# Three edits in a two-block transformer kernel: who rounds the bucket table, how the second and third weight units are split, and when the SSD state is added

### Which function is being tuned?

```python
# first block: the opening
h = rms_norm(x, norm_mix[0])                      # (512, 1024)
b_gate, c_gate, u = split(h @ a_w_in, 3)          # 12 weight units of 256 columns: "conv_in"
x = x + (b_gate * conv3(c_gate * u)) @ a_w_out
# bias tables, used by both attentions: rel_bias[t5_bucket(dist)]
#   in the kernel: table = rel^T (16 heads) x one_hot(bucket)  (34 x 2221)
# second block: SSD, per chunk c of tokens and group of 8 heads
y_diag = (C B^T * L) @ xdt                        # within the chunk
y_off  = (C @ prev_state) * exp(cs)               # from the state before the chunk
y      = y_diag + y_off + d_skip * x
```

### What was edited?

Three edits. First, the rounding of the one-hot bucket table (34 x 2221) goes from GpSimd, where it ran as soon as the table had landed, to ScalarE, behind the copy of the spread norm; the semaphore counts follow. Second, the second unit is split in two halves of 1024 columns, and TensorE starts it on the first half; the root of the norm stands ahead of the third unit's split on ScalarE; and the sums over partitions stand at the eighth feature tile of the second unit's first half, not the sixth, the spread at the sixth of its second, not the fifth. Third, in the SSD rounds the addition of the state's part (`yoff`) to Y is done in the next round, behind that round's `turned`, except for the last chunk of a group; `y_done` is signalled before the addition.

```diff
--- before.py
+++ after.py
@@ -526,10 +526,9 @@
             pool.dma_start(consts[:, :, :], io["consts"]).then_inc(consts_loaded, 16)
             pool.wait_ge(consts_loaded, 16)
             pool.wait_ge(tab_inputs, 48)
-            nc.gpsimd.tensor_tensor(bucketr[:, :], buckets[:, :], ones[0:REL2, 0:1].to_broadcast([REL2, TAB]), ALU.mult).then_inc(tab_inputs, 1)
             for n, (r, rows) in enumerate(((rel, REL), (rel2, REL2))):
                 nc.gpsimd.tensor_tensor(relp[0:rows, n, 0, :], r[:, :], ones[0:rows, 0:HEADS], ALU.mult).then_inc(tab_inputs, 1)
-                pool.wait_ge(tab_inputs, 48 + 2 * n + 2)
+                pool.wait_ge(tab_inputs, 48 + 2 * n + 1)
                 nc.gpsimd.tensor_tensor(relp[0:rows, n, 1, :], r[:, :], relp[0:rows, n, 0, :].bitcast(F32), ALU.subtract).then_inc(tab_inputs, 1)
             stage_keys(0)
             pool.wait_ge(q_lo, KT)
@@ -687,11 +686,15 @@
                     act.wait_ge(sq_add, k - 2)
                 nc.scalar.activation(sq[:, k % 2, N_META:] if k else acc[:, N_META:], X[:, k, N_META:], ACT.Square).then_inc(sq_done, 1)
                 if k == 1:
-                    split_high(1, 0)
-            next_unit("conv_in", 0)
+                    act.wait_ge(landed[1], 16)
+                    nc.scalar.activation(whi[:, 1, 0:UCOLS // 2], raw[:, 1, 0:UCOLS // 2], ACT.Copy).then_inc(front_hi, 1)
+                    nc.scalar.activation(whi[:, 1, UCOLS // 2:UCOLS], raw[:, 1, UCOLS // 2:UCOLS], ACT.Copy).then_inc(hi_done, 1)
             act.wait_ge(vecs_loaded, 16)
             norm_root(0)
+            next_unit("conv_in", 0)
             norm_spread(0)
+            act.wait_ge(tab_inputs, 48)
+            nc.scalar.activation(bucketr[:, :], buckets[:, :], ACT.Copy).then_inc(front_hi, 1)
 
             def copy_table(n):
                 a, b = TAB_CUTS[n]
@@ -1070,11 +1073,14 @@
 
         @block.tensor
         def _(pe):
-            def unit(layer, c, rhs, m_tiles=2, k_tiles=KT, turn=0, turn_m=2, ready=None, free=None, beside={}, read=None):
+            def unit(layer, c, rhs, m_tiles=2, k_tiles=KT, turn=0, turn_m=2, ready=None, free=None, beside={}, read=None, halved=False):
 
 
                 s = (U0[layer] + c) % 2
-                pe.wait_ge(lo_done, turn + (U0[layer] + c + 1))
+                if halved:
+                    pe.wait_ge(front_lo, 2)
+                else:
+                    pe.wait_ge(lo_done, turn + (U0[layer] + c + 1))
 
                 if layer != "conv_in" or c > 1:
                     pe.wait_ge(mt_free, turn * turn_m + (T0[layer] + turn_m * c - turn_m) if free is None else free)
@@ -1159,7 +1165,8 @@
                                 mm.then_inc(mt_full, 1)
 
             def table_product(n):
-                pe.wait_ge(tab_inputs, 48 + 5)
+                pe.wait_ge(tab_inputs, 48 + 4)
+                pe.wait_ge(front_hi, 3)
                 if n >= 3:
                     pe.wait_ge(tab_copied, n - 2)
                 a, b = TAB_CUTS[n]
@@ -1177,7 +1184,7 @@
             for n in range(12):
                 nc.tensor.matmul(ps[:, 4, :], Glo[:, 0, 0:P], Glo[:, 0, :], start=True, stop=True)
             first_unit()
-            unit("conv_in", 1, H1, beside={(0, 5): first_sum, (1, 4): lambda: norm_spread(0)})
+            unit("conv_in", 1, H1, beside={(0, KT // 2): lambda: pe.wait_ge(lo_done, 2), (0, 7): first_sum, (1, 5): lambda: norm_spread(0)}, halved=True)
             for c in range(2, 12):
                 tables = {}
                 if c in (2, 3):
@@ -1874,7 +1881,10 @@
                     dve.wait_ge(sq_add, k - 1)
                 nc.vector.tensor_tensor(acc[:, N_META:], acc[:, N_META:], sq[:, k % 2, N_META:], ALU.add).then_inc(sq_add, 1)
                 if k == 1:
-                    split_low("conv_in", -1)
+                    dve.wait_ge(front_hi, 2)
+                    nc.vector.tensor_tensor(wlo[:, 1, 0:UCOLS // 2], raw[:, 1, 0:UCOLS // 2], whi[:, 1, 0:UCOLS // 2].bitcast(F32), ALU.subtract).then_inc(front_lo, 1)
+                    dve.wait_ge(hi_done, 2)
+                    split_low("conv_in", -1, part=1)
             dve.wait_ge(consts_loaded, 16)
             norm_scale(0)
             split_low("conv_in", 0)
@@ -2301,17 +2311,21 @@
                     for j in range(SSD_HPG // 2):
                         y = Y[:, 4 * gg + j, at:at + w]
                         last = nc.vector.scalar_tensor_tensor(y, y, skip_vec(4 * gg + j), ps[:, 6, j * P:j * P + w], ALU.mult, ALU.add)
+                    last.then_inc(y_done, 1)
+
+                def state_added(gg, c):
+
+                    at, w = CHUNKS[c]
                     if c:
-                        own.mark(last)
+                        dve.wait_ge(y_done, i * 10 + (gg * NC + c + 1))
                         own.wait()
                         y = Y[:, 4 * gg:4 * gg + 4, at:at + w]
-                        last = nc.vector.tensor_tensor(y, y, yoff[:, :, :], ALU.add)
-                    last.then_inc(y_done, 1)
+                        own.mark(nc.vector.tensor_tensor(y, y, yoff[:, :, :], ALU.add))
 
                 def gated(q):
                     dve.wait_ge(z_silu, i * 8 + (q + 1))
                     if q % 4 == 0:
-                        dve.wait_ge(y_done, i * 10 + 5 * (q // 4 + 1))
+                        own.wait()
                     nc.vector.tensor_tensor(Y[:, q, CUT:], Y[:, q, CUT:], late(stg[:, q % 2, :]), ALU.mult).then_inc(z_new, 1)
 
                 def add_square(q):
@@ -2345,6 +2359,8 @@
                         group_variance(0)
                     if r in SCAN_AT:
                         turned(*SCAN_AT[r])
+                    if r - 1 in SCAN_AT and SCAN_AT[r - 1][1] < NC - 1:
+                        state_added(*SCAN_AT[r - 1])
                     if r not in (0, 20) and i + r != 1:
                         evacuate(r - 1)
                     if r in SCAN_AT:
@@ -2361,6 +2377,8 @@
                         convolve(r - 1)
                     if r in SCAN_AT:
                         scanned(*SCAN_AT[r])
+                        if SCAN_AT[r][1] == NC - 1:
+                            state_added(*SCAN_AT[r])
                     if r == 18:
                         split_low("half", 8, i * 14)
                     if 12 < r < 20:
```

### What does the profiler show before the change?

How to read it: one execution, slowest core, us unless ns; L and a number is a source line. 1 busy time by engine, 2 the same in 40 slices (tenths; PEclk the granted TensorE clock), 3 DMA queues, 4 the chain that set the end, 5 groups by cost and what they waited for, 6 DMA issues and landing times.

```text
span 2425.6 us, 36432 instructions
## 1 busy us (share of the span) xinstructions
PE 2393.7 (99%) x14879; PEld 2113.2 (87%) x14879; DVE 1534.5 (63%) x2811; ACT 866.9 (36%) x1356; POOL 105.0 (4%) x120
## 2 busy tenths in 40 slices
PE   8999999999999999999999999999999999999998
PEld 6788888888889988888889899989999999998997
DVE  6556344355569955445358977887666656883784
ACT  4123122233445633122144772674333333212212
POOL 1000000000022000000001210210100000000000
PEclk9999999999999999999999999999999999999999
DMA  4236224324342112222322532542212222223223
GB/s 155 103 91 143 103 87 137 124 88 132 112 132 62 53 51 89 87 104 86 102 88 95 126 96 88 123 105 88 89 68 76 76 88 88 87 100 126 87 99 109
DMA packets 67625, 239.17 MB, mean 99 GB/s; under 512 B 22482, under 2 KB 33170, under 8 KB 43634
## 3 DMA queue, kind: packets, MB, share of 16 engines
q1 hardware_dynamic: 31044, 200.14, 23.4%
q0 software_dynamic: 5952, 18.44, 4.0%
q10 hardware_dynamic: 30496, 18.73, 3.4%
HBM read 228.41 MB, written 10.09 MB: 98 GB/s over the span
## 4 chain that ended last, share of the span: by engine, by line
PE 87%; DVE 9%; issue 2%; ACT 1%; DMA 1%; DVEq 0%; SPq 0%; ACTq 0%
PE ps L1093 43%; PE ps L1414 23%; PE ps L1698 5%; PE ps L1525 3%; PE ps L1356 3%; PE ps L1259 1%; PE ps L1337 1%; DVE wlo L1746 1%; PE ps L1627 1%; PE ps L1218 1%; PE ps L1601 1%; DVE Y L2303 1%; DVE Y L2244 1%; DVE L L2277 1%; DVE Y L2308 0%
## 5 line engine op out<-in xcount | busy, mean ns | idle before, releaser
L588 ACT ACTIVATE whi<-raw 128x2048 fp32r<-128x2048 f32 (+2 forms) x186 | 347.7, 1869 | 860.8 <-PE ps L1093 454.5
L1746 DVE TENSOR_TENSOR wlo<-raw,whi 128x2048 fp32r<-128x2048 f32 (+3 forms) x210 | 418.2, 1991 | 72.2 <-ACT whi L588 71.9
L1093 PE MATMUL ps<-parts,whi 128*128 128x512 f32 x1328 | 421.0, 398 | 0.9 <-DVE wlo L1746 0.9
L1414 PE MATMUL ps<-parts,whi 128*128 128x258 f32 (+1 forms) x2400 | 403.1, 290 | 1.2 <-issue 0.8
L1414 PEld LDWEIGHTS ps<-parts,whi 128*128 128x128 f32 x2400 | 331.2, 189 | 11.4 <-issue 10.0
L1093 PEld LDWEIGHTS ps<-parts,whi 128*128 128x128 f32 x1328 | 249.6, 189 | 63.8 <-issue 3.7
L1093 PE MATMUL ps<-parts,wlo 128*128 128x512 f32 x664 | 263.4, 397 | 0.0
L1414 PE MATMUL ps<-parts,wlo 128*128 128x258 f32 (+1 forms) x1200 | 242.5, 284 | 0.0
L1093 PE MATMUL ps<-Mhi,whi 128*128 128x512 f32 x512 | 203.0, 396 | 0.0
L1093 PE MATMUL ps<-Mlo,whi 128*128 128x512 f32 x512 | 203.0, 396 | 0.0
L1093 PE MATMUL ps<-Mhi,wlo 128*128 128x512 f32 x512 | 203.0, 396 | 0.0
(11 more groups left out here) (418 smaller groups left out, 3955.1 us busy)
## 6 DMA issues: line engine op xcount, KB each, us to landing
raw<-in_stream SPq DMA_DIRECT2D x186, 1024.0 KB, 4.8
csb<-sums_d POOLq DMA_DIRECT2D x16, 512.0 KB, 5.9
bands<-scratch ACTq DMA_DIRECT2D x7, 1024.0 KB
near<-bands ACTq DMA_DIRECT2D x16, 256.0 KB, 2.8
csf<-sums_d POOLq DMA_DIRECT2D x32, 128.0 KB, 6.0
tabs<-bands ACTq DMA_DIRECT2D x8, 418.0 KB, 4.3
X<-in_x SPq DMA_DIRECT2D x4, 512.0 KB, 7.1
Q_odd<-parts POOLq DMA_DIRECT2D x8, 256.0 KB, 5.1
```

Of the source, the lines that this page charges most:

```text
L588: nc.scalar.activation(whi[:, s, 0:cols], raw[:, s, 0:cols], ACT.Copy).then_inc(hi_done, 1)
L1093: mm = nc.tensor.matmul(out, w[:, s, at], x(k), start=k + j == 0, stop=k == k_tiles - 1 and j == 2)
L1414: mm = nc.tensor.matmul(ps[:, 2 * par + h, 0:w], wt[:, s, at], x[:, k, a + h * w:a + (h + 1) * w], start=k + j == 0, stop=k == k_tiles - 1 ...
L1746: low = nc.vector.tensor_tensor(wlo[:, s, a:b], raw[:, s, a:b], whi[:, s, a:b].bitcast(F32), ALU.subtract)
```

### What were the times without the change?

| what | value |
|---|---|
| median of 3 runs | 2425.54 us (2423.2 to 2428.19) |
| the profiled execution | 2427.37 us, span 2425.6 us |
| TensorE matmul busy | 2393.7 us (99%) |
| VectorE busy | 1534.5 us (63%) |
| ScalarE busy | 866.9 us (36%) |
| GpSimd busy | 105.0 us (4%) |
| chain that ended last | TensorE 87%, VectorE 9%, issue 2% |

### What was predicted before the run?

TensorE was taken to bound the kernel nearly everywhere. The opening's 5.4 + 2.2 - 0.6 = 7.0 us and 2 us from the SSD rounds made 9 us: 2425.5 - 9 = 2416.5 us, range 2412 to 2420.5.

### Did it help?

New time over old: 0.9972, so close to no change.

| kernel | median of 20 runs | lowest to highest |
|---|---|---|
| before | 2424.53 us | 2421.54 to 2433.34 us |
| after | 2417.52 us | 2416.17 to 2426.62 us |

The ratio is 0.9972, with a 95% interval of 0.9960 to 0.9983: the change gains 0.28%, 7.0 us between the medians. The forecast was 2416.5 us, in a range of 2412 to 2420.5. Neither set of runs is one group. After, 14 of 20 runs lie between 2416.2 and 2418.3 us, one at 2420.7 and five between 2425.9 and 2426.6. Before, ten lie between 2421.5 and 2423.5, six between 2425.5 and 2428.2, four above 2431.

A forecast was written before the change was run, and what follows sets the result against it.

The forecast's parts named there:

- Blocking by GpSimd: Opening: GpSimd's 3.88 us bucket-table rounding and VectorE's last addition of squares block each other; six additions take 8.29 us, not 4.1.
- The sum for the opening: From the opening to the third unit: 5.4 + 2.2 - 0.6 = 7.0 us gained, lasting to the end.
- 5.4 us of waits: Opening: TensorE's waits for the second unit's low part (0.85 us) and the last sum of squares (4.56 us) both go.
- 2.2 us of clock: First 40 us: TensorE's granted clock averages 0.91 after idling; 2.2 us of matmul and sum time come back.
- a new wait of 0.6: Third unit's start: spread norm and first PSUM reads, moved against TensorE by one tile, cost a new 0.6 us wait.
- The sum for the SSD rounds: SSD rounds: deferred addition brings decayed L about 0.7 us earlier; 2 of TensorE's 4.7 us of waits saved.
- The rival of a slower kernel: SSD: later state addition delays evacuation and new state 0.7 us in 16 rounds, costing 11 us; 2430 us; slower chance 0.03.
- the two waits: Opening: TensorE's 0.85 us for the second unit's low part and 4.56 us for the last sum of squares; both go.

### Why the prediction met the time, and the step that failed

**The main cause.** In the profiled run the changed kernel's TensorE begins the third weight unit at 32.53 us instead of 39.44, and keeps these 6.9 us; the SSD stage gives another 2.0. In the opening two things stood in the way. First, GpSimd's rounding of the bucket table held VectorE's last addition of squares, which took 4.3 us instead of 0.7 (the six took 8.29 us, not 4.67); TensorE idled 4.56 us for it and then ran at a lower clock. That happens only when the rounding begins first. Where it begins after the addition, as in one traced execution with the same code in the opening, the third unit begins at 35.30 us without any edit to the opening. With the table on ScalarE alone it began at 35.66 us, and with the table left on GpSimd and held until the additions were done at 35.53 us; in both traces the table landed after the last addition had begun, so they show the free opening and not a cure. The cure shows in the times: none of the 22 runs of these two kernels lies between 2426.4 and 2428.1 us, where the kernel before has 18 of 30. That these 18 had the held opening is inferred from that and from the one traced run of before at 2427.37 us; one execution of each kernel was traced.

Second, once the addition is free, the norm waits for ScalarE, which split the third unit (and first waited for it to land) before it took the root: with the root alone put back behind the split, the changed kernel's third unit began at 35.92 us, 3.4 us later, and its lowest time rose by 3.2 us. This order on ScalarE is the main part of the gain against the undisturbed runs of before. The split of the second unit in halves is worth 0.5 us at the third unit; without it the lowest time is 1.8 us above, and the other 1.3 us stay open.

**Blocking by GpSimd: right.** The forecast read it from the 8.29 us of the six additions and the 3.88 us of GpSimd in the same place. After, the additions take 4.67 us (not the 4.1 of six bare ones, as each waits for ScalarE's square). With the rounding put back on GpSimd in the changed kernel, a multiplication of 128 x 4 numbers that began during it took 2.83 us instead of 0.16, and ended 0.02 us after it. An addition that began before the rounding ran in its usual time, and the rounding took 4.30 us instead of 3.88. A reading of PSUM and a reciprocal, with one SBUF input or none, ran beside the rounding in 0.16 and 0.18 us. The Trainium skill, "SBUF — State Buffer", section "SBUF: two separate sides", says that a VectorE instruction with two SBUF inputs and a GpSimd instruction that reads SBUF take one pair of ports as an exclusive lock, and that whichever starts first keeps it for the whole instruction. The traces agree with it in each of these three points.

**The sum for the opening: right, 7.0 us forecast and 6.9 measured.** The forecast added up 5.4 us of waits and 2.2 us of clock, less a new wait of 0.6. The waits of together 5.4 us went but for 0.20 us; the new wait is 0.74; that leaves 2.4 us for the clock. The sums over partitions alone fell from 1.84 to 1.02 us with the clock at full speed. This holds between the two traced executions.

**The sum for the SSD rounds: right in size, 2 us forecast and 2.0 measured.** TensorE's wait for the decayed L fell from 4.7 to 1.0 us, and 2.0 us of it came back, 1.2 as a wait for the convolved Y and 0.8 for the normed parts. The forecast had named other returns, a wait for the new state or for an evacuation, and its 2 of 4.7 us was a choice and not a working; that the size came out is in part luck. With the later state addition alone the stage was 1.7 us shorter; without it, in two kernels, 0.2 us longer.

**The rival of a slower kernel: wrong.** It wanted the later addition to delay the evacuation and the state by 0.7 us in each of 16 rounds. VectorE does the same 16 additions in the same time (11.1 us before, 11.0 after), only in another order, and no wait for an evacuation is among TensorE's waits from 1330 to 1720 us, before or after.

**The step that failed: to take 9 us off the measured median as if every run of the kernel before had the opening of its trace.** GpSimd's rounding began at 23.05 us in that trace and the sixth addition at 23.15. In another execution of the same opening the addition began at 23.38 us and the rounding at 23.52, the addition went first, and the third unit began at 35.30 us. So the kernel before races itself: against its runs with a held addition the opening gains 6.9 us, against the others about 3 (2.8 to 3.1 by the three traces with a free addition). The gain between the lowest runs is 5.4 us (2421.54 and 2416.17), not 9, and 3 + 2 us account for most of it; between the medians, which mix both kinds and other disturbances, it is 7.0. The forecast of 2416.5 us still meets the undisturbed runs of after (2416.2 to 2418.3), and this is in part luck. The profiled run of before, 2427.37 us, was long by about 4 us for the held opening and by 1.7 us for a lower clock at 870 us; taken off, that gives about 2421.7, one of its low runs. The forecast set off from 2425.5, between the kinds, 1.9 us below the run whose rows it used, and didn't allow for the 1.7 us. The two slips nearly cancel.

**How the gain divides among the edits: not foreseen.** The forecast gave the two waits to the table's move. With the table alone the time is that of the kernel before's own lowest runs, near 2421.5 us; with the table back on GpSimd and the other two edits kept, it is 2416.8 to 2417.7 us in its undisturbed runs, 0.6 us above the changed kernel between the lowest. The table's move takes the race out of the opening (alone, it brought the median from 2427.5 to 2422.2 us); the earlier root, the halves and the later addition make the lowest times lower.

### What carries over to other kernels?

When a row of the trace is several times as long as its neighbours of the same shape, look for the other engine that is busy just then and at how close the two starts are: if a landing transfer decides by 0.1 us which goes first, the kernel has two times, and a trace shows one of them. Sort the run times before a saving is taken off a median. When an experiment is to take such a collision away, see in its own trace whether the two starts would have collided at all. On an engine that works in order, a small instruction that others wait for goes ahead of a long one that has to wait for a transfer anyway.

### What did the runs show of the hardware that was not expected?

- Only some VectorE instructions are held by a GpSimd instruction. A 128 x 4 multiplication with two SBUF inputs took 2.83 us instead of 0.16; a reading of PSUM and a reciprocal ran beside the same rounding in 0.16 and 0.18 us. It works the other way too: GpSimd's 3.88 us became 4.30 when an addition was already running, and a 33 x 16 instruction of 0.21 us became 0.75 when it began 0.02 us behind an addition. In these four cases, the held instruction ended at the end of the holder plus its own usual time, less 0.13 to 0.15 us.
- A stretch of TensorE at a granted clock of 0.50 near 700 us, worth 10 us, lies in the traced run of the changed kernel and in that of the changed kernel with the table back on GpSimd; a shorter one (0.53 over 700 to 710 us) in that of the kernel before with the later state addition. Five of 20 runs of after lie near 2426 us. In the changed kernel TensorE had been busy 10.00 of 10 us at a clock of 1.00 from 680 to 690 us, and the clock fell near 695, so no idle time that the trace shows came ahead of it; what brought it on stays open. The later state addition alone had more of its runs high (eight of 12 at 2427.8 us and above) than before had (seven of 30 above 2431), which isn't explained either.
- Idle time alone didn't settle the clock in the opening. With 4.56 us of it, up to 27.62 us, the granted clock averaged 0.54 over 25 to 30 us and 0.78 over 30 to 35 us; with 2.37 us, up to 31.02 us, 0.66 over 30 to 35 us. With 0.93 us, up to 23.55 us, it averaged 0.67 over 25 to 30 us in one trace, and with 0.90 us in two others it stayed at 1.00.
